# Depthwise convolution of a one-core encoder layer: taps moved from VectorE and GpSimd to ScalarE, partial sums moved from PSUM to SBUF

### What does this kernel compute?

```python
D_MODEL = 2048; SEQ = 256; N_META = 16; CONV_WIDTH = 31        # L = 272 tokens with the meta tokens

def conformer_conv(x, pw1_w, pw1_b, dw_w, dw_b, ln_g, ln_b, pw2_w, pw2_b):
    a, gate = jnp.split(x @ pw1_w + pw1_b, 2, axis=-1)
    u = a * jax.nn.sigmoid(gate)
    u = lax.conv_general_dilated(
        u, dw_w[:, None, :], window_strides=(1,), padding=[(CONV_WIDTH - 1, 0)],
        dimension_numbers=('NWC', 'WIO', 'NWC'), feature_group_count=u.shape[-1]) + dw_b
    u = jax.nn.silu(layer_norm(u, ln_g, ln_b))
    return u @ pw2_w + pw2_b
...
h = layer_norm(DEEPNORM_ALPHA * h + conformer_conv(...), ln_mix_g, ln_mix_b)
h = layer_norm(DEEPNORM_ALPHA * h + moe_ffn(h, ...), ln_ffn_g, ln_ffn_b)
```

### Which lines change?

Of the 31 taps VectorE keeps 16 and ScalarE does 15. VectorE's two chains accumulate in SBUF (`terms[:, 0:2]`) and no longer in PSUM. ScalarE writes its 15 products beside them (`terms[:, 2:17]`), six of them first; GpSimd then adds three of these six to the other three in one instruction of 768 elements, which now stands between the tile's two low parts. VectorE adds the remaining 14 terms with one `tensor_reduce` that reads them with a stride of 256 elements. The projections get all eight PSUM banks, the statistics use banks 6 and 7 afterwards, VectorE copies its per-channel parameters once for four tiles, and its four passes are a loop for the last three.

```diff
--- before.py
+++ after.py
@@ -53,13 +53,12 @@
 LOOKUPS = BLOCKS + 1
 PW2_LEAD = 2
 N_CONSTS = 9
-ACT_TAPS = 5
-POOL_SUMS = 3
+TERMS = 17
+ACT_TAPS = TERMS - 2
+POOLED = 3
 DVE_TAPS = TAPS - ACT_TAPS
-TERMS = 17
-PAIR_OF = (0, 1, 2, 1)
-TILE_OPS = 1 + DVE_TAPS + 2
-TAP_OPS = 4 * TILE_OPS
+TILE_OPS = 1 + DVE_TAPS + 1
+TAP_OPS = 1 + 4 * TILE_OPS
 
 
 def build(nc, xT_in, x_in, par_in, w1, w2, b2, ln1_g, ln1_b, ln2_g, ln2_b, rw_in, rb_in, wg, wu, wd, out):
@@ -96,6 +95,7 @@
         gain_bias = sb("gain_bias", [P, 2, D])
         gain, bias = gain_bias[:, 0, :], gain_bias[:, 1, :]
         par = sb("par", [P, KT * PAR])
+        par_now = sb("par_now", [P, 4 * PAR])
         glu_sig = sb("glu_sig", [P, 2, LEN])
         u = sb("u", [P, 2, PAD + LEN])
         terms_r = under("terms_r", [P, TERMS, SEQ])
@@ -164,9 +164,6 @@
 
         ps = ctx.enter_context(nc.psum_tensor("ps", [P, 8, 512], f32))
 
-        taps_a, taps_b = ps[:, 6, 0:SEQ], ps[:, 6, SEQ:2 * SEQ]
-        ps_mean, ps_var = ps[:, 7, 0:SEQ], ps[:, 6, 0:SEQ]
-
         ps_gu, ps_mid, ps_pT = ps[:, 0, :], ps[:, 1, 0:256], ps[:, 1, 256:512]
         ps_y, ps_x, ps_add = ps[:, 2:4, :], ps[:, 4:6, :], ps[:, 6:8, :]
 
@@ -187,6 +184,7 @@
         glu_s = sem("glu_s")
         taps = sem("taps")
         pool_terms = sem("pool_terms")
+        products = sem("products")
         pooled = sem("pooled")
         sums = sem("sums")
         centred = sem("centred")
@@ -195,7 +193,6 @@
         root = sem("root")
         var_ready = sem("var_ready")
         root_made = sem("root_made")
-        pool_steps = sem("pool_steps")
         scaled = sem("scaled")
         silu_c = sem("silu_c")
         pw2 = sem("pw2")
@@ -421,22 +418,16 @@
 
             def pool_sum(tile):
 
-                steps = (POOL_SUMS - 1) * tile
                 pool.wait_ge(pool_terms, tile + 1)
-                nc.gpsimd.tensor_tensor(terms[:, 0:2, :], terms[:, 0:2, :], terms[:, 2:4, :], ALU.add
-                                        ).then_inc(pool_steps, 1)
-                pool.wait_ge(pool_steps, steps + 1)
-                nc.gpsimd.tensor_tensor(terms[:, 0, :], terms[:, 0, :], terms[:, 1, :], ALU.add
-                                        ).then_inc(pool_steps, 1)
-                pool.wait_ge(pool_steps, steps + 2)
-                nc.gpsimd.tensor_tensor(terms[:, 0, :], terms[:, 0, :], terms[:, 4, :], ALU.add).then_inc(pooled, 1)
+                first, last = terms[:, 2:2 + POOLED, :], terms[:, TERMS - POOLED:TERMS, :]
+                nc.gpsimd.tensor_tensor(first, first, last, ALU.add).then_inc(pooled, 1)
 
             def low_pass(i):
 
                 for j in range(4):
                     low(8 * i + 2 * j + PARTS, 2 * j % 4)
+                    pool_sum(4 * i + j)
                     low(8 * i + 2 * j + 1 + PARTS, (2 * j + 1) % 4)
-                    pool_sum(4 * i + j)
 
             def inverse_root(count, dst, var):
 
@@ -493,18 +484,23 @@
                     act.wait_ge(w_used, 8 * i + 2 * j + 2)
 
                     if j < 2:
-                        wait(act, taps, (i - 1) * TAP_OPS + (j + 2) * TILE_OPS + 1)
+                        wait(act, taps, (i - 1) * TAP_OPS + 1 + (j + 2) * TILE_OPS + 1)
                     else:
-                        act.wait_ge(taps, i * TAP_OPS + (j - 2) * TILE_OPS + 1)
-                    nc.scalar.activation(glu_sig[:, j % 2, :], ps[:, 2 * PAIR_OF[j] + 1, 0:LEN], ACT.Sigmoid,
+                        act.wait_ge(taps, i * TAP_OPS + 1 + (j - 2) * TILE_OPS + 1)
+                    nc.scalar.activation(glu_sig[:, j % 2, :], ps[:, 2 * j + 1, 0:LEN], ACT.Sigmoid,
                                          bias=par[:, ds((4 * i + j) * PAR + 1, 1)]).then_inc(glu_s, 1)
                     high(8 * i + 2 * j + 1 + PARTS, 2 * j + 1 + PARTS)
-                    act.wait_ge(taps, i * TAP_OPS + j * TILE_OPS + 1)
-                    for m in range(ACT_TAPS):
-                        k = DVE_TAPS + m
+                    act.wait_ge(taps, i * TAP_OPS + 1 + j * TILE_OPS + 1)
+
+                    order = list(range(2, 2 + POOLED)) + list(range(TERMS - POOLED, TERMS)) \
+                        + list(range(2 + POOLED, TERMS - POOLED))
+                    for at, m in enumerate(order):
+                        k = DVE_TAPS + m - 2
                         ins = nc.scalar.activation(terms[:, m, :], u[:, j % 2, k:k + SEQ], ACT.Copy,
                                                    scale=par[:, ds((4 * i + j) * PAR + 5 + k, 1)])
-                    ins.then_inc(pool_terms, 1)
+                        if at == 2 * POOLED - 1:
+                            ins.then_inc(pool_terms, 1)
+                    ins.then_inc(products, 1)
 
             gates_of(0)
             with act.Fori(1, KT // 4) as i:
@@ -611,21 +607,23 @@
 
 
             def conv_pass(i):
+                base = i * TAP_OPS
+                wait(dve, taps, base)
+                nc.vector.tensor_copy(par_now[:, :], par[:, ds(4 * i * PAR, 4 * PAR)]).then_inc(taps, 1)
                 for j in range(4):
-                    at = (4 * i + j) * PAR
-                    count = (4 * i + j) * TILE_OPS
-                    wait(dve, taps, count)
+                    count = base + 1 + j * TILE_OPS
+                    dve.wait_ge(taps, count)
                     dve.wait_ge(glu_s, 4 * i + j + 1)
                     nc.vector.scalar_tensor_tensor(
-                        out=u[:, j % 2, PAD:PAD + LEN], in0=ps[:, 2 * PAIR_OF[j], 0:LEN],
-                        scalar=par[:, at:at + 1], in1=glu_sig[:, j % 2, :],
+                        out=u[:, j % 2, PAD:PAD + LEN], in0=ps[:, 2 * j, 0:LEN],
+                        scalar=par_now[:, j * PAR:j * PAR + 1], in1=glu_sig[:, j % 2, :],
                         op0=ALU.add, op1=ALU.mult).then_inc(taps, 1)
                     dve.wait_ge(taps, count + 1)
                     for k in range(DVE_TAPS):
-                        tap = par[:, at + 5 + k:at + 6 + k]
-                        src, dst = u[:, j % 2, k:k + SEQ], (taps_a, taps_b)[k % 2]
+                        tap = par_now[:, j * PAR + 5 + k:j * PAR + 6 + k]
+                        src, dst = u[:, j % 2, k:k + SEQ], terms[:, k % 2, :]
                         if k == 0:
-                            ins = nc.vector.tensor_scalar(dst, src, tap, par[:, at + 2:at + 3],
+                            ins = nc.vector.tensor_scalar(dst, src, tap, par_now[:, j * PAR + 2:j * PAR + 3],
                                                           ALU.mult, ALU.add)
                         elif k == 1:
                             ins = nc.vector.tensor_scalar(dst, src, tap, None, ALU.mult)
@@ -634,25 +632,27 @@
                             ins = nc.vector.scalar_tensor_tensor(out=dst, in0=src, scalar=tap, in1=dst,
                                                                  op0=ALU.mult, op1=ALU.add)
                         ins.then_inc(taps, 1)
-                    tile = conv[:, 4 * i + j, :]
+                    dve.wait_ge(taps, count + 1 + DVE_TAPS)
+                    dve.wait_ge(products, 4 * i + j + 1)
                     dve.wait_ge(pooled, 4 * i + j + 1)
-                    dve.wait_ge(taps, count + 1 + DVE_TAPS)
-                    nc.vector.tensor_tensor(tile, taps_a, terms[:, 0, :], ALU.add).then_inc(taps, 1)
-                    dve.wait_ge(taps, count + 2 + DVE_TAPS)
-                    nc.vector.tensor_tensor(tile, taps_b, tile, ALU.add).then_inc(taps, 1)
-
-            for i in range(KT // 4):
+                    nc.vector.tensor_reduce(conv[:, ds(4 * i + j, 1), :].rearrange("p o t -> p (o t)"),
+                                            terms[:, 0:TERMS - POOLED, :].rearrange("p m t -> p t m"),
+                                            AX.X, ALU.add
+                                            ).then_inc(taps, 1)
+
+            conv_pass(0)
+            with dve.Fori(1, 4) as i:
                 conv_pass(i)
 
 
             dve.wait_ge(sums, 1)
-            done(nc.vector.tensor_copy(mean_sb, ps_mean))
+            done(nc.vector.tensor_copy(mean_sb, ps[:, 6, 0:SEQ]))
             for c in range(4):
                 part = conv[:, 4 * c:4 * c + 4, :]
                 nc.vector.tensor_tensor(part, part, mean_sb.rearrange("p (o t) -> p o t", o=1)
                                         .broadcast_to([P, 4, SEQ]), ALU.subtract).then_inc(centred, 1)
             dve.wait_ge(sums, 2)
-            nc.vector.tensor_scalar(var_c, ps_var, LN_EPS, None, ALU.add).then_inc(var_in, 1)
+            nc.vector.tensor_scalar(var_c, ps[:, 7, 0:SEQ], LN_EPS, None, ALU.add).then_inc(var_in, 1)
             dve.wait_ge(root, 1)
             done(nc.vector.reciprocal(rstd_c, rstd_c))
             refine(rstd_c, var_c, newton)
@@ -893,12 +893,10 @@
                     j = c // 2
                     first = isinstance(i, int) and c == 0
 
-                    before_i, before_j = {0: (i - 1, 0), 1: (i - 1, 3), 2: (i - 1, 2), 3: (i, 1)}[j]
```

(21 more changed lines are left out.)

### What does the profiler show before the change?

The page is one execution under the profiler, slowest core; times in us unless marked ns, Lnnn a source line. Parts: engine busy times, 40 slices in busy tenths (PEclk is TensorE's granted clock), DMA queues, the critical chain, the costliest instruction groups (busy, mean ns, idle before and its releaser), DMA issues.

```text
span 1353.0 us, 16204 instructions
## 1 busy us (share of the span) xinstructions
PE 1226.5 (91%) x6135; PEld 646.1 (48%) x6135; DVE 438.9 (32%) x880; ACT 249.3 (18%) x316; POOL 275.2 (20%) x119
## 2 busy tenths in 40 slices
PE   6999999999699998999899899979998997999892
PEld 5999996687443432343244234323423432343240
DVE  2899998402811221212022121202211120211206
ACT  4545453432310100010011001000100200010020
POOL 6999996186200000000000000000000000000000
PEclk9999998999899999999999999999999999999996
DMA  9656655156479999999999999999999999999981
GB/s 286 193 167 176 186 178 233 35 194 232 193 296 421 422 421 421 421 421 421 422 422 422 422 422 422 422 422 421 422 421 422 422 422 421 422 422 422 422 338 63
DMA packets 127764, 464.66 MB, mean 343 GB/s; under 512 B 7281, under 2 KB 74865, under 8 KB 75633
## 3 DMA queue, kind: packets, MB, share of 16 engines
q1 hardware_dynamic: 127730, 464.21, 86.3%
HBM read 462.09 MB, written 2.10 MB: 343 GB/s over the span
## 4 chain that ended last, share of the span: by engine, by line
DMA 57%; PE 20%; POOL 13%; issue 4%; DVE 3%; SPq 2%; ACT 1%; POOLq 0%; DVEq 0%; ACTq 0%
DMA ring<-in_wu 56%; POOL ring_r L419 10%; PE ps L1085 10%; PE ps L983 5%; POOL terms L426 1%; PE ps L1123 1%; PE ps L1046 1%; SPq L354 1%; POOL terms L429 1%; PE ps L933 1%; PE ps L1065 1%; DMA ring<-in_w 1%; PE ps L958 1%; DVE stats L682 0%; DVE terms_r L720 0%
## 5 line engine op out<-in xcount | busy, mean ns | idle before, releaser
L1085 PE MATMUL ps<-ring,gain_bias 128*64 128x512 f32 x2048 | 462.4, 603 | 60.7 <-DMA ring<-in_wu 60.2
L1085 PEld LDWEIGHTS ps<-ring,gain_bias 128*64 128x64 f32 x2048 | 156.0, 138 | 362.3 <-issue 361.0
L419 POOL TENSOR_TENSOR ring_r<-ring,ring_r 128x2048 fp32r<-128x2048 f32 x48 | 220.9, 4620 | 59.4 <-ACT ring_r L475 59.4
L1123 PE MATMUL ps<-ring,xT 128*64 128x512 f32 x1024 | 226.8, 595 | 4.6 <-DVE xT L856 4.6
L444 POOL TENSOR_TENSOR rstd<-mv,minus_half 128x1 f32<-128x1 f32 x4 | 2.2, 550 | 1002.1 <-DVE mv L685 1002.1
L851 DVE TENSOR_TENSOR xT<-xT,ps 128x256 f32<-128x256 f32 x32 | 13.5, 421 | 477.0 <-ACT xT L562 477.0
L634 DVE SCALAR_TENSOR_TENSOR ps<-u,par,ps 128x256 f32<-128x256 f32 x384 | 151.8, 482 | 0.0
L912 PE MATMUL ps<-x_hi,ring_r 128*128 128x272 f32 x1024 | 136.3, 290 | 13.3 <-ACT ring_r L475 12.3
L1123 PEld LDWEIGHTS ps<-ring,xT 128*64 128x64 f32 x1024 | 70.7, 137 | 147.1 <-issue 139.3
L912 PEld LDWEIGHTS ps<-x_hi,ring_r 128*128 128x128 f32 x1024 | 132.5, 190 | 13.6 <-ACT ring_r L475 12.3
L1065 PE MATMUL ps<-xT,pickT 128*128 128x512 f32 x256 | 124.4, 619 | 2.2 <-DVE xT L866 2.2
(11 more groups left out here) (138 smaller groups left out, 636.9 us busy)
## 6 DMA issues: line engine op xcount, KB each, us to landing
ring<-in_wg SPq DMA_DIRECT2D x128, 1024.0 KB, 22.7
ring<-in_wu SPq DMA_DIRECT2D x128, 1024.0 KB, 24.8
ring<-in_wd SPq DMA_DIRECT2D x128, 1024.0 KB, 20.4
ring<-in_w SPq DMA_DIRECT2D x48, 1024.0 KB, 6.1
xT<-in_xT SPq DMA_DIRECT2D x2, 1088.0 KB, 8.6
h<-in_x SPq DMA_DIRECT2D x1, 2048.0 KB, 7.6
gain_bias<-in_ln_g SPq DMA_DIRECT2D x2, 1024.0 KB, 7.2
gain_bias<-in_ln_b SPq DMA_DIRECT2D x2, 1024.0 KB, 6.3
```

Of the source, the lines that this page charges most:

```text
L419: nc.gpsimd.tensor_tensor(ring_r[:, lo_slot(c), :], ring[:, raw_slot(c), :], ring_r[:, hi_slot(c), :].bitcast(f32), ALU.subtract).then_inc ...
L1085: mm = nc.tensor.matmul(ps_gu[hh * SLOTS:(hh + 1) * SLOTS, :].rearrange("p (a f) -> p a f", a=2), xgT[:, g * 8 + c0 + c, q, :], ring[:, s: ...
L1123: mm = nc.tensor.matmul(ps_y[g * SLOTS:(g + 1) * SLOTS, nb, :], midT[:, f % 2, (f // 2) * SLOTS:(f // 2 + 1) * SLOTS], ring[:, s, g * 1024 ...
```

### How fast was the old version?

| quantity | value |
|---|---|
| time, median of 3 runs (range) | 1354.78 us (1353.18 to 1356.74) |
| the profiled execution: own time, span | 1354.78 us, 1353.0 us |
| busy over the span: PE, DVE, ACT, POOL | 91%, 32%, 18%, 20% |
| in 100 to 150 us: PE, DVE, ACT, POOL busy | 50.00, 48.48, 24.86, 49.37 us |
| PE, first projection: first and last matmul | 12.34 us, 210.3 us |
| GLU (L619) of the first and of the last tile | 31.12 us, 215.36 us |
| mean of the channels at VectorE (L649) | 230.49 us |
| GpSimd sums of one tile (L426, 512 elements; L429 and L432, 256 each) | 1.30, 0.74, 0.74 us |
| VectorE tensor_tensor of 256 and of 1024 elements (L640, L652) | 0.42, 1.22 us |
| VectorE from the start of a GLU to the first tap of L634 | 1.38 us |
| DMA busy from 400 to 450 us (experts) | all of the time, 421 GB/s |

### What did the forecast say?

It took VectorE's taps and GpSimd, taking turns, as the bound: 1.4 + 14 x 0.395 + 11.1 + 3.9 = 21.9 us a tile against 12.28; fifteen periods add 144 us, the last tile 3, about 1500; predicted 1495, range 1415 to 1525.

### Faster or slower?

The kernel now needs 9.4% more time.

The changed kernel takes 1482.88 us (1482.44 to 1483.32, 4 runs) against 1355.68 us (1353.18 to 1356.74, 4 runs) before: 1.0937 times as long, 95% interval 1.0924 to 1.0951. The loss is 127 us.

The account below looks back on a forecast made before the run.

Parts of the forecast that it names:

- TensorE and GpSimd full before, so lighter sums gain nothing: Convolution tiles: 96 matmuls take 12.06 us, GpSimd's low parts (9.21) and sums (2.7) fill the same period; lighter sums gain nothing alone.
- taps that do not collide: Strongest opposing case: TensorE stays the bound, last GLU some 4 us earlier, end near 1348 us; faster was given 0.06.
- Taps and GpSimd exclude each other: Convolution tiles: 14 taps reading both inputs from SBUF cannot overlap GpSimd; a like instruction took 3.75 us against 2.43 alone.
- They take turns in every tile, 21.9 us each: GpSimd's sum and two low parts (11.1 us) fall among the taps; a tile takes 21.9 us against 12.28.
- a low part under the reduce as its alternative: If a low part runs under VectorE's reduce, a tile takes 17 to 18 us and the kernel 1425 to 1440.
- The reduce takes 3.9 us: VectorE's added reduce of 3,584 elements: about 3.9 us, estimated from the slope between 256 and 1024 elements (0.42 to 1.22).
- the sum of about 1500 us: Whole kernel: fifteen periods cost 15 x 9.6 = 144 us more, the last tile some 3 more, giving about 1500 us.
- The stages behind shift whole: Stages after the convolution move later by the whole delay, their own length unchanged.

### Why was the prediction right, and which of its steps were off?

**The main cause.** The change moved VectorE's two running sums of the convolution from PSUM to SBUF. That gave 14 of the 16 taps of each tile (a tap is one multiply-add instruction of 256 elements) two SBUF inputs, and such an instruction and the GpSimd operations of this kernel exclude each other. With the sums back in PSUM, and the PSUM banks divided as before to make room, the changed kernel took 1380.6 us instead of 1482.9, so 102 of the 127 us lost are due to it; with the sums moved to SBUF and nothing else changed, the kernel before went from 1354.7 to 1518.2 us (one run). The other 25 to 30 us are the strided reduce that adds a tile's 14 terms: read in the order of SBUF (which adds other elements, and so only prices the reading) it took 3.89 us instead of 6.4 to 6.7, and with both undone the kernel took 1351.1 us.

**TensorE and GpSimd full before, so lighter sums gain nothing: right to within 3.5 us.** With both costs away TensorE was busy for all of 100 to 150 us and a tile took 12.00 us, the length of its 96 matmuls; the kernel was then 3.5 us faster than before, as the last GLU (the gated product on VectorE that opens a tile) came 5 us earlier. The prediction gave 1348 us for taps that do not collide.

**Taps and GpSimd exclude each other: right.** It was read from one instruction of the kernel before, a subtraction with two SBUF inputs that took 3.75 us beside a low part (GpSimd's subtraction of 2048 elements, two for each tile, some 4.6 us each) and 2.43 alone. In the changed kernel single taps last 4.85 us beside a low part. In the kernel before, the taps ran under the same low parts at 0.48 us each, because their running sum lay in PSUM. The Trainium skill, "SBUF — State Buffer", section "Who interferes with whom", states that a VectorE instruction with two SBUF inputs contends with a GpSimd instruction that reads SBUF. The Trainium skill, "SBUF — State Buffer", section "Summary: rules for kernel authors", states that of these two the second to issue is blocked until the first has finished. The 4.85 us taps agree; a GpSimd sum that stood for 5.20 us behind 14 taps, each an instruction of its own, does not, and there the measurement decides.

**They take turns in every tile, 21.9 us each: wrong in its form.** The step that failed is the assumption that a GpSimd operation gets in after one tap. In 8 of the 16 tiles it did not: 14 taps ran through in 5.62 us while the sum, released 2 us after they began, waited until the last one was done (5.20 us for a sum of 1.86). Its low parts then ran under the reduce, which does not collide, so such a tile took some 15.2 us; the prediction had named a low part under the reduce as its alternative, with 17 to 18 us. In the other tiles the sum got in, and a tap stood behind the sum and behind each low part: 15.95 us for the taps, 25.3 for the tile. There the first tap too, with one SBUF input, stood behind a low part (1.89 us instead of 0.41), which the prediction put at nothing. The mean was 20.39 us. What decides which engine wins is not settled. In the changed kernel every sum that came 2.0 to 2.1 us after the first of the 14 taps was held off, and every one that came at most 0.64 us after it got in; but with the sums moved to SBUF in the kernel before, sums that came 1.7 us after the first of 24 taps were held off in three tiles and got in in six, so the time of the release alone does not decide.

**The reduce takes 3.9 us: wrong for this operand.** The slope was taken from additions of two operands that read neighbouring elements, and the reduce agrees with it when it reads so too (3.89 us). The changed kernel's reduce steps by 256 elements of 4 bytes from term to term, and took 6.4 us. The Trainium skill, "SBUF — State Buffer", section "Specifications (TRN2)", states that SBUF has lines of 16 bytes, that at least two accesses to a line are needed for full bandwidth, and that each step to a new line costs. Here every step is one, and the trace agrees in direction (6.4 against 3.89 us).

**The sum.** The two errors had opposite signs: 2.5 us a tile too little for the reduce, and some 4 too much for the turns. 15 x 20.39 instead of 15 x 21.9 us is 23 us less; the last tile and the mean cost 6 or 7 us more where 3 were put. So the sum of about 1500 us stood 17 over the measured 1482.9, and the 1495 that was given 12. That it came so close is in part luck: no tile took 21.9 us.

**The stages behind shift whole: right.** From the mean of the channels, the end of the convolution, to the end of the kernel it took 1122.6 us with the change and 1122.5 before.

### What carries over to other kernels?

Before work on VectorE is made cheaper by moving its operands, look at which memory each input comes from and what GpSimd does at the same time: with the running sums in PSUM 26 taps a tile ran under GpSimd's work and kept VectorE busy for 168.3 us in all, and with the sums in SBUF 16 taps took 196.8. Read a suspected collision from a pair of equal instructions in the trace, one beside the other engine and one alone. Price a reduction by how it steps through memory, not by its element count alone.

### What did the runs show of the hardware that was not expected?

- A run of VectorE instructions can hold off a waiting GpSimd operation to its end: a sum of 1.3 us stood for 8.70 us beside 24 taps with two SBUF inputs, and one of 1.86 us for 5.20 us beside 14. At other times the same engines took turns, one tap to one GpSimd operation; sums that came 1.7 us after the first of 24 taps met both.
- A `tensor_scalar` with one SBUF input and an SBUF output is blocked by a low part too: the first tap of a tile took 0.41 us free, and 1.89 or 4.38 us beside a low part. With its output in PSUM it took 0.55 us throughout. A `tensor_copy` from SBUF to SBUF is blocked in the same way: 144 elements took 0.22 us free and up to 3.85 us beside a low part.
- A `tensor_reduce` of SBUF is not blocked by GpSimd: 3.89 us in all 16 tiles when it read neighbouring elements, with low parts beside it or without. With a stride of 1 KB it takes 6.15 to 6.86 us, 1.7 to 1.9 ns an element against 1.08.
